# Joining the other tokens' block and the own block of a retention and mLSTM step without a barrier

### What is the reference?

```python
h = rms_norm(x, norm1_g) * (1 + sc1) + sh1
rq, rk, rv, rg, mqk, mv, mo, mgate = split(h @ w_in)          # one projection, 1024 wide input
ret_y = group_norm(retention_scan(rq, rk, rv) both ways) * silu(rg)
mq, mk = split(silu(centred_conv(mqk)))
ml_y = group_norm(mlstm_scan(mq, mk, mv, mgate) both ways) * sigmoid(mo)
x = x + g1 * (concat(ret_y, ml_y) @ w_out)
h = rms_norm(x, norm2_g) * (1 + sc2) + sh2
x = x + g2 * (square(relu(h @ w_ff1)) @ w_ff2)
```

### What was edited?

Both functions now add their programs to one block, so each engine passes from the last pair to the own block with no barrier, and waits on semaphores of the memory it needs. Own hT (high and low) and the weight pieces 0 and 1 are made in the last pair, ahead of the sigmoid of the keys on ScalarE and of the key product on VectorE. The last two key transposes go behind own piece 0, and the own gates behind them. One of the two scans over the gate rows moves into the last pair.

```diff
+            mixer = Scope(nc, c2, "mixer")
+            block = c2.enter_context(nc.Block())
-            other_tokens(nc, a, s, keep, out)
+            other_tokens(nc, a, s, keep, out, mixer, block)
...
+def scan_rows(dve, grows, zero, d):
+    rows, cols = ((slice(G, G + 32), slice(OTHER, 0, -1)), (slice(G + 32, 2 * G), slice(1, OTHER + 1)))[d]
+    return dve.tensor_tensor_scan(grows[rows, cols], grows[rows, cols], zero[rows, 0:1].to_broadcast([32, OTHER]), 0.0, ALU.add, ALU.add)
...
@@ other_tokens, ScalarE @@
+                if p == PAIRS - 1:
+                    send_rows()
...
+                    act.wait_ge(done, job_number(p, JOBS.index(("rv", 1))) + 1)
+                    for c in range(CHUNKS):
+                        ks = slice(c * CK, (c + 1) * CK)
+                        if c == 0:
+                            act.wait_ge(own_ready, 2)
+                        act.activation(own_hT[:, 0, ks, :], x[:, ks, :], ACT.Copy).then_inc(own_hi, 1)
+                    for n in range(2):
+                        act.wait_ge(keep["own_loaded"][n], 16)
+                        act.activation(keep["own_w"][:, n, 0, :], own_w_raw[:, n, 1, :], ACT.Copy).then_inc(own_w_hi, 1)
                 act.wait_ge(conv_step, 3 * (p + 1))
                 act.activation(sig, conv, ACT.Sigmoid).then_inc(sig_ready, 1)
...
-            act.wait_ge(own_ready, 2)
-            for c in range(CHUNKS):
-                ks = slice(c * CK, (c + 1) * CK)
-                act.activation(own_hT[:, 0, ks, :], x[:, ks, :], ACT.Copy).then_inc(own_hi, 1)
@@ other_tokens, VectorE @@
+                if p == PAIRS - 1:
+                    dve.wait_ge(rows_done, PAIRS)
+                    dve.wait_ge(zero_ready, 1)
+                    scan_rows(dve, grows, zero, 0).then_inc(scanned, 1)
                 rotate(1)
...
+                if p == PAIRS - 1:
+                    sum_tiles(GROUPS - 1)
...
                     normalise(GROUPS - 1)
-                add_state(2 * p + 1)
+                    keep_window(0)
+                else:
+                    add_state(2 * p + 1)
...
+                if p == PAIRS - 1:
+                    keep_window(1)
+                    for c in range(CHUNKS):
+                        ks = slice(c * CK, (c + 1) * CK)
+                        dve.wait_ge(own_hi, c + 1)
+                        dve.tensor_tensor(own_hT[:, 1, ks, :], x[:, ks, :], own_hT[:, 0, ks, :].bitcast(F32), ALU.subtract
+                                          ).then_inc(own_lo, 1)
+                    for n in range(2):
+                        dve.wait_ge(own_w_hi, n + 1)
+                        dve.tensor_tensor(keep["own_w"][:, n, 1, :], own_w_raw[:, n, 1, :], keep["own_w"][:, n, 0, :].bitcast(F32),
+                                          ALU.subtract).then_inc(own_w_lo, 1)
                 dve.wait_ge(sig_ready, p + 1)
                 dve.scalar_tensor_tensor(out=conv, in0=conv, scalar=KSCALE, in1=sig, op0=ALU.mult, op1=ALU.mult).then_inc(k_ready, 1)
...
+                    add_state(2 * p + 1)
                     add_state(TILES)
-                    keep_window(0)
-                    keep_window(1)
@@ own_mixer, TensorE @@
+                    if n == 0:
+                        pe.wait_ge(others["own_lo"], KT // 2)
+                        for bank in range(3):
+                            pe.wait_ge(*others[f"bank{bank}_read"])
...
                 last.then_inc(done, 1)
+                if n == 0:
+                    others["turn_keys"](pe)
+                    gates()
@@ own_mixer, VectorE @@
-            split_weights(0)
-            split_weights(1)
...
                     dve.wait_ge(zeroed, 4)
-                    scan_gates()
+                    scan_rows(dve, grows, wide_zero, 1).then_inc(scanned, 1)
@@ own_mixer, SyncE @@
+            sp.wait_ge(*others["weights_spent"])
...
+            others["store_keys"](sp)
             sp.wait_ge(gate_read, 1)
...
+            sp.wait_ge(*others["k_stored"])
+            sp.wait_ge(*others["v_stored"])
             for i in range(KV_RING):
                 load_kv(i)
```

More of the change, by code:

```diff
@@ L99, with __init__ @@
 class Scope:
-    def __init__(self, nc, ctx, name):
-        self.nc, self.ctx, self.name, self.sems = nc, ctx, name, []
-        ctx.callback(self.close)
+    def __init__(self, nc, ctx, name, owner=None):
+        self.nc, self.ctx, self.name = nc, ctx, name
+        self.sems = owner.sems if owner else []
+        if owner is None:
+            ctx.callback(self.close)
     def sb(self, name, shape, dtype=F32):
@@ L153, in build @@
         keep["o"] = keep["x"][:, :, 0:OWN]
+        keep["own_w_hi"], keep["own_w_lo"] = whole.sem("own_w_hi"), whole.sem("own_w_lo")
         keep["own_loaded"] = [whole.sem(f"own_w_loaded{i}") for i in range(RING_OWN)]
@@ L159, in build, with other_tokens @@
             keep["wg"] = c2.enter_context(nc.sbuf_tensor("wg", [P, 2, KT * NG + P - NG], F32R))
-            other_tokens(nc, a, s, keep, out)
+            mixer = Scope(nc, c2, "mixer")
+            block = c2.enter_context(nc.Block())
+            other_tokens(nc, a, s, keep, out, mixer, block)
             keep["first_raw"] = ctx.enter_context(nc.sbuf_tensor("first_raw", [P, FIRST, KT, P], F32, side="right"))
             keep["first_loaded"] = ctx.enter_context(nc.semaphore("first_loaded"))
-            own_mixer(nc, a, s, keep, out)
+            own_mixer(nc, a, s, keep, out, mixer, block)
         output_mlp(nc, a, s, keep, out)
-def other_tokens(nc, a, s, keep, out):
+def other_tokens(nc, a, s, keep, out, mixer, block):
     SLOTS = 3
@@ L187, in other_tokens @@
     with ExitStack() as ctx:
-        m = Scope(nc, ctx, "oth")
-        with nc.sbuf_tensor("own_hT", [P, 2, KT, OH], F32R) as own_hT, nc.sbuf_tensor("own_w_raw", [P, RING_OWN, 2, D], F32) as own_w_raw:
+        m = Scope(nc, ctx, "oth", mixer)
+        with (nc.sbuf_tensor("own_hT", [P, 2, KT, OH], F32R) as own_hT, nc.sbuf_tensor("own_w_raw", [P, RING_OWN, 2, D], F32) as own_w_raw,
+              nc.sbuf_tensor("own_valid", [P, OH], F32) as own_valid, nc.sbuf_tensor("own_half", [P, OH // 2], F32) as own_half):
             keep["own_hT"], keep["own_w_raw"] = own_hT, own_w_raw
+        with (nc.sbuf_tensor("own_hT_place", [P, 2, KT, OH], F32R), nc.sbuf_tensor("own_w", [P, RING_OWN, 2, D], F32R) as own_w):
+            keep["own_w"] = own_w
         with nc.sbuf_tensor("oth_w_raw0", [P, 2, 2, KT, W], F32) as raw0, nc.sbuf_tensor("oth_w_raw1", [P, 2, 2, KT, W], F32) as raw1:
@@ L264, in other_tokens @@
         halves, norm_spread, own_loaded, own_ready = (m.sem(n) for n in ("halves", "norm_spread", "own_loaded", "own_ready"))
-        own_hi = m.sem("own_hi")
+        own_hi, own_lo, scanned = m.sem("own_hi"), m.sem("own_lo"), m.sem("scanned")
+        own_w_hi, own_w_lo = keep["own_w_hi"], keep["own_w_lo"]
         done, act_read, dve_read = m.sem("done"), m.sem("act_read"), m.sem("dve_read")
@@ L270, in other_tokens @@
         s_loaded, s_stored, s_step = m.sem("s_loaded"), m.sem("s_stored"), m.sem("s_step")
-        block = ctx.enter_context(nc.Block())
         def job_number(p, i):
@@ L299, in width, with store_keys, turned_bank, turn_keys @@
             return columns(g).stop - columns(g).start
+        def store_keys(sp, p, t):
+            sp.wait_ge(*read_of(p, ("T", t)))
+            sp.dma_start(s["kml"][2 * p + t], kml[t]).then_inc(k_stored, 16)
+        def turned_bank(p, t):
+            if p == PAIRS - 1:
+                return (acc[:, BANKS - 1, :], norm_ps[:, :])[t]
+            return acc[:, job_number(p, JOBS.index(("T", t))) % BANKS, :]
+        def turn_keys(pe, p, t):
+            pe.wait_ge(k_ready, p + 1)
+            for h in range(HEADS):
+                last = pe.transpose(turned_bank(p, t)[:, h * HD:(h + 1) * HD], conv[:, h, t, :], keep["ident"][:, :])
+            last.then_inc(done, 1)
+        def take_turned(act, p, t):
+            act.wait_ge(done, job_number(p, JOBS.index(("T", t))) + 1)
+            act.wait_ge(k_stored, 16 * 2 * p)
+            act.wait_ge(turned, 2 * p + 2)
+            act.activation(kml[t], turned_bank(p, t), ACT.Copy).then_inc(act_read, 1)
+        def last_turn_of(pe):
+            pe.wait_ge(*read_of(PAIRS - 1, ("mk", 2)))
+            pe.wait_ge(xn_ready, GROUPS)
+            for t in range(2):
+                turn_keys(pe, PAIRS - 1, t)
+        def last_turn_to(act):
+            for t in range(2):
+                take_turned(act, PAIRS - 1, t)
+        def last_stores(sp):
+            for t in range(2):
+                store_keys(sp, PAIRS - 1, t)
+        LAST_PRODUCT = job_number(PAIRS - 1, JOBS.index(("mv", 1))) + 1
+        keep["others"] = {
+            "turn_keys": last_turn_of, "take_keys": last_turn_to, "store_keys": last_stores,
+            "weights_spent": (done, LAST_PRODUCT), "own_lo": own_lo, "own_scanned": scanned, "zero": zero,
+            "bank0_read": read_of(PAIRS - 1, ("mk", 2)), "bank1_read": read_of(PAIRS - 1, ("mk", 3)),
```

(91 more changed lines are left out.)

7 lines of the change are left out of this document (1 added, 6 removed).

### What did one profiled run look like?

The page is one execution under the profiler, slowest core; times in us unless marked ns, Lnnn a source line. Parts: engine busy times, 40 slices in busy tenths (PEclk is TensorE's granted clock), DMA queues, the critical chain, the costliest instruction groups (busy, mean ns, idle before and its releaser), DMA issues. The chain is left out here.

```text
span 941.7 us, 13390 instructions; the slowest of 8 cores (931.7 to 941.7 us)
## 1 busy us (share of the span) xinstructions
PE 842.5 (89%) x5198; PEld 756.6 (80%) x5198; DVE 569.1 (60%) x1151; ACT 366.6 (39%) x628; POOL 20.9 (2%) x28
## 2 busy tenths in 40 slices
PE   1668899999999999996898989999799999999993
PEld 1558788898989888885587877778688999999993
DVE  4779556374646556376777775665537667843331
ACT  2564434332423334334642333443425655433320
POOL 1000000000000000000000000000000000000000
PEclk9988899999999999997898998999798999999996
DMA  8992402415151422353859512450743675555413
GB/s 257 309 297 69 140 29 66 121 34 141 35 141 40 120 61 74 109 153 99 271 117 244 184 59 68 119 135 1 232 133 134 226 246 157 167 168 158 152 50 51
DMA packets 60878, 126.34 MB, mean 134 GB/s; under 512 B 8264, under 2 KB 33608, under 8 KB 60176
## 3 DMA queue, kind: packets, MB, share of 16 engines
q1 hardware_dynamic: 60592, 125.38, 44.7%
q10 hardware_dynamic: 224, 0.12, 0.0%
HBM read 115.17 MB, written 10.17 MB: 133 GB/s over the span
## 5 line engine op out<-in xcount | busy, mean ns | idle before, releaser
L124 PE MATMUL oth_acc<-oth_w,oth_hT 128*128 128x512 f32 x336 | 134.4, 400 | 0.0
L125 PE MATMUL oth_acc<-oth_w,oth_hT 128*128 128x512 f32 x336 | 134.2, 399 | 0.0
L126 PE MATMUL oth_acc<-oth_w,oth_hT 128*128 128x512 f32 x336 | 134.0, 399 | 0.0
L124 PE MATMUL mlp_acc<-mlp_yT,mlp_w 128*128 128x294 f32 x320 | 99.4, 311 | 7.7 <-DVE mlp_yT L2162 5.4
L125 PE MATMUL mlp_acc<-mlp_yT,mlp_w 128*128 128x294 f32 x320 | 97.6, 305 | 0.0
L126 PE MATMUL mlp_acc<-mlp_yT,mlp_w 128*128 128x294 f32 x320 | 97.6, 305 | 0.0
L124 PE MATMUL mlp_acc<-mlp_fT,mlp_w 128*128 128x294 f32 x256 | 77.0, 301 | 0.0
L126 PEld LDWEIGHTS oth_acc<-oth_w,oth_hT 128*128 128x128 f32 x336 | 64.2, 191 | 15.2
L125 PE MATMUL mlp_acc<-mlp_fT,mlp_w 128*128 128x294 f32 x256 | 76.3, 298 | 0.0
L126 PE MATMUL mlp_acc<-mlp_fT,mlp_w 128*128 128x294 f32 x256 | 76.1, 297 | 0.0
L124 PEld LDWEIGHTS oth_acc<-oth_w,oth_hT 128*128 128x128 f32 x336 | 64.5, 192 | 14.3
(11 more groups left out here) (293 smaller groups left out, 1854.2 us busy)
## 6 DMA issues: line engine op xcount, KB each, us to landing
first_raw<-in_w_ff SPq DMA_DIRECT2D x32, 512.0 KB, 3.6
mlp_raw<-in_w_ff SPq DMA_DIRECT2D x32, 512.0 KB, 3.6
oth_ada<-in_w_ada SPq DMA_DIRECT2D x96, 128.0 KB, 2.4
own_w_raw<-in_w_heads SPq DMA_DIRECT2D x24, 512.0 KB, 3.6
oth_stage<-in_w_ada SPq DMA_DIRECT2D x8, 1024.0 KB, 13.1
x<-in_x_other SPq DMA_DIRECT2D x6, 1040.0 KB, 9.2
oth_w_raw<-in_w_in SPq DMA_DIRECT2D x8, 512.0 KB, 13.6
oth_w_raw<-in_w_in SPq DMA_DIRECT2D x4, 1024.0 KB
```

The costliest lines, as they stand in the source:

```text
L124: pe.matmul(acc, left(1, k), right(0, k), start=(first and k == 0), stop=False)
L125: pe.matmul(acc, left(0, k), right(1, k), start=False, stop=False)
L126: last = pe.matmul(acc, left(0, k), right(0, k), start=False, stop=(final and k == n - 1))
```

### What were the times without the change?

| | |
|---|---|
| time, 3 runs | 944.31 us median (943.88 to 975.13) |
| profiled execution | 943.96 us, span 941.7 us on the slowest core |
| TensorE busy in the span | 842.5 us (89%) |
| VectorE busy | 569.1 us (60%) |
| ScalarE busy | 366.6 us (39%) |
| DMA | 126.34 MB, 134 GB/s |
| last transposes of the others start | 427.50 us |
| first own instruction of ScalarE, after the barrier | 437.69 us |
| copy of the own gates from PSUM starts | 442.91 us |
| granted clock of TensorE, 430 to 435, 435 to 440, 440 to 445 us | 0.61, 0.50, 0.86 |

### What was expected?

The change was taken to act on some 35 us of 944, with the row chain governing behind the gates; +0.5 us at the gates and -3.9 us for the moved scan gave -3.4 us, 940.8 us, range 935.5 to 944.8.

### What happened to the run time?

About level: a run takes 0.38% more time than it did.

| | before | after |
|---|---|---|
| time, 13 runs each | 943.88 us median | 946.74 us median |
| ratio of after to before | | 1.0038, interval 1.0024 to 1.0052 |
| profiled execution | 943.96 us, slowest core 941.7 | 947.14 us, slowest core 945.3 |
| VectorE, ScalarE busy | 569.1, 366.6 us | 568.9, 366.6 us |
| the last pair's mask or w_ada loads, waited for by VectorE | 0.3 us | 6.0 us |

The account below looks back on a forecast made before the run.

Parts of the forecast that it names:

- The step that failed: VectorE, last pair: convolution ends near 424.3 us, a window product (1.35 us) replacing a state sum of like size.
- The chain behind the convolution: Second window product, ScalarE's roundings, sigmoid with table load and first value bank's copy end about 433.2; TensorE idles about 6 us.
- The clock fell to its 1.2 GHz level in the gap: TensorE at the join: clock still falls to 1.2 GHz and costs the same 1.9 us at restart.
- The first own weight piece (piece 0): TensorE, own block, from 433.2 us: piece 0 takes 4.1 us, 6 at the low clock.
- The copy of the own gates: After piece 0, moved transposes (1.0) and gates (3.2): gates end near 443.4 us, before 442.9; +0.5 us.
- The row chain behind the gates: Own block: one of two scans (3.9 of 7.8 us) moved out, so piece 4's low half comes 3.9 us earlier after the gates.
- TensorE's stop ahead of the fifth weight piece: Own block, piece 4 waiting for its low half: the 4.1 us stop stays, because piece 0 is already done.
- a way to a slower kernel: Last pair: scan, earlier sums and low-half subtractions delay VectorE's reads and k_ready; TensorE stalls twice, 947 us; over 2% slower: 0.01.

Follow-up runs that it names:

- one edit: Changed kernel with the five raw weight pieces and the mask issued one quarter load earlier, first timing: 0.9977 (0.9898 to 1.0055) of the kernel before.

### Why was the prediction wrong, and where it was right?

The forecast was 940.8 us (range 935.5 to 944.8), 3.4 below the kernel before; the change measured 946.74 against 943.88 us, ratio 1.0038 (1.0024 to 1.0052), above the range and the other way. The main cause is one late transfer burst. The change put a gate scan (3.9 us) and two reductions with their join ahead of VectorE's sum of two quarters of the modulation weights w_ada in the last pair. SyncE issues the next quarters only after that sum, and the five raw weight pieces of the own block (512 KB each) only after those quarters. So the burst started 4.7 us later, and the loads behind it in the queue, the own mask and the next w_ada quarters, landed after VectorE needed them: VectorE waited 6.0 us on average where it had waited 0.3. The moved work did not itself make VectorE late: VectorE began to normalise the second group of own tokens 29.7 us after ScalarE's first square of own tokens, against 30.5 before the change. With nothing changed but the issue of the pieces and the mask, one quarter load earlier, the waits were 0.6 us and the kernel took 940.54 us, 0.9972 of the kernel before (0.9957 to 0.9986), where the changed kernel on the same chip took 947.30 us, 1.0036.

The lateness has two parts, which no run separates. The burst came later, and the window product that needs the mask (the product of the own tokens with the validity mask) stands earlier in VectorE's order than before the change. An estimate for the slowest core: with the burst 4.7 us earlier the mask would have landed at 420.6 instead of 425.3 us, and VectorE was ready for it at 419.2, so some 1.4 of the 6.1 us would have stayed. The run with the earlier issue starts the burst 12.6 us after the own squares, against 19.1 us before the change and 23.8 in the changed kernel, and so removes both parts.

The Trainium skill, "DMA: Bandwidth & Descriptors", section "Queues, rings and completion order", states that on each DMA engine descriptors are consumed in the order of the ring. The trace agrees: 148 KB took 9.9 us to land behind the five pieces, and 3.3 us on the same core when issued ahead of them.

Point by point:

- The step that failed: VectorE's convolution of the keys would end near 424.3 us, because a window product only took the place of a state sum of like size. The size was right (1.39 us), but the product needed the mask. On core 0, from which the forecast's times were read, VectorE waited 4.6 us for it, and the convolution ended at 428.7 us. The forecast didn't ask when the mask and the quarters would land, or what SyncE waited for before it issued them.
- The chain behind the convolution was sized well. From the second window product to the end of the first bank's copy the forecast had 8.8 us; the slowest core measured 8.7 (431.82 to 440.51). With the burst earlier TensorE idled 5.4 us at the join, forecast about 6.
- The clock fell to its 1.2 GHz level in the gap, as forecast. The first own weight piece (piece 0) was given 6 us with the restart; on core 0 it took from 437.45 to 443.30 us, 5.85. Over the 8 cores it took 5.8 to 7.0 us, 6.6 on average, so this term was 0.6 us short.
- The copy of the own gates was forecast 0.5 us later than before; it came 5.7 us later (62.7 against 57.0 us behind the own squares, mean of 8 cores). With the burst earlier it came at 58.1 us in one profile and at 56.5 in another, on both sides of the 57.5 forecast. So the error of this term is the late burst, to within 1 us.
- The row chain behind the gates was forecast 3.9 us shorter, because one of the two scans had moved, and the stretch from the gates' copy to the first head's copy became 3.7 us shorter (45.1 to 41.4). With both scans back in the own block it was 44.3, so the scan is 2.9 of it; what makes up the other 0.8 wasn't isolated. TensorE's stop ahead of the fifth weight piece stayed, as forecast: 4.3 to 4.5 us on each core, forecast 4.1.
- Left out altogether: the join into the output block, where TensorE waits for the first low half, went from 5.4 to 6.1 us on all 8 cores, in the changed kernel and in the one with the earlier burst. With the 2.1 us by which the stretch from the own squares to the first head's copy grew, that is 2.8 us, near the measured 2.9. The closeness proves little: the part between that copy and the output block took 174.5 us before, and 174.9 and 175.6 in two profiles of the changed kernel.
- The forecast named a way to a slower kernel, 947 us: the moved work delays VectorE's own reads, and TensorE stalls twice. That the time came out there is luck, for the mechanism was another. The moved VectorE work did the harm by holding back SyncE's issue.

A second suspect was ScalarE's order in the last pair, with the roundings and a table load of 1.28 us ahead of the sigmoid and of the first value bank's read. With the sigmoid and that read first, TensorE's idle time fell from 10.5 to 7.9 us, but the gates' copy came only 1.7 us earlier: a smaller cost than the late burst. With the mask alone issued first, the gates' copy gained only 1.2 us, because the wait moved to the next load in the queue.

The Trainium skill, "ScalarE: Activation LUTs", section "What ACT_TABLE_LOAD costs", gives about 1283 ns for a table load; the trace agrees with 1.28 us. It adds a drain and comes to about 2.66 us for each switch of table; there the measurement differs, as on core 3 only 1.31 us passed from the end of the last rounding (437.66) to the start of the sigmoid (438.97).

### What carries over to other kernels?

When work is moved ahead of an instruction that another engine's queue waits for, follow that semaphore into the queue: the cost may be a transfer issued late, not the moved work. Before relying on a small load, look at what stands in front of it in the queue and at when that is issued; bringing the small load alone to the front moved the wait to its neighbour, while issuing the whole burst earlier removed it. A stretch measured between fixed points on all cores can show more than the totals: two profiles of the changed kernel gave 104.1 and 103.9 us, while the total of one edit had an interval of 0.990 to 1.006 on one chip. It has a scatter of its own, as that edit's stretch was 99.4 us on that chip and 97.6 on another.

### What was unexpected of the hardware?

- The mask of 148 KB landed 9.9 us after its issue behind 2.6 MB and 3.3 us after it when it went first.
- With the barrier between the blocks gone, TensorE's wait for the first low half at the next join, into the output block, grew by 0.7 us (5.4 to 6.1), wherever the moved work was put. The semaphores of both blocks are now cleared in one place; whether that is the cause wasn't tried.
- The clock in the gap at the join: in the changed kernel, with TensorE idle for 11.6 us, it read 0.50 from 435 to 445 us on the slowest core, with 4.35 us of TensorE work in it. With the burst earlier and 5.4 us idle it still read 0.50 from 430 to 435 us on core 1. With the sigmoid moved ahead of the roundings too, TensorE idled 2.8 to 2.9 us on every core: on core 1 the clock read 1.00 from 434 to 450 us and piece 0 took 4.3 us, on core 3 it read 0.66 from 429 to 432 us and piece 0 took 5.8 us. What makes the difference is open.
